# Projection weights in chunks of 512 columns by half the contraction instead of 256 columns by all of it

### What does this kernel compute?

```python
def token_mixer(x, l, P, cache):
    h = rms_norm(x, P['norm_mix'][l])
    z = jnp.einsum('btd,dn->btn', h, P['w_in'][l])      # d = 1024
    a_q, a_k, a_v, b_q, b_k, b_v, b_g, b_lr, c_qkv, c_z, c_b, c_a, gates = jnp.split(z, split_points(), axis=-1)
    ...
    merged = (g_a * jnp.einsum('btc,cd->btd', o_a, wb[0]) + g_b * jnp.einsum('btc,cd->btd', o_b, wb[1])
              + g_c * jnp.einsum('btc,cd->btd', o_c, wb[2]))
    out = jnp.einsum('btd,de->bte', merged, P['w_out'][l])
    return out, (tuple(bufs), s_b, s_c, new_conv)
```

### What does the change do?

A chunk is now 512 columns by half the contraction, still 1 MB, and two chunks together serve four tiles. TensorE waits for both at the first of the four tiles, and both slots are given back when the fourth is done. The ring, the number of loads and the matmuls stay as they were; a row of a load is 2 KB in place of 1 KB.

```diff
             for q in range(CH_PROJ):
-                place(n0 + q, q % RING, (l, "p", 2 * q + 1))
+                place(n0 + q, q % RING, (l, "p", 4 * (q // 2) + 3))
...
                 if n < CH_PROJ:
-                    col = w_in_col(2 * n)
-                    return a["w_in"][l].rearrange("(k p) n -> p k n", p=P)[:, :, col:col + 256]
+                    col, k0 = w_in_col(4 * (n // 2)), 4 * (n % 2)
+                    return a["w_in"][l].rearrange("(k p) n -> p k n", p=P)[:, k0:k0 + 4, col:col + 512]
...
-                k = 2 if src.shape[1] == 2 else KT
-                sp.dma_start(v3(slot_ap(s_), k), src).then_inc(landed[s_], 16)
+                sp.dma_start(v3(slot_ap(s_), src.shape[1]), src).then_inc(landed[s_], 16)
...
             def proj(l, j):
-                n = CH0[l] + j // 2
-                if j % 2 == 0:
+                n = CH0[l] + 2 * (j // 4)
+                if j % 4 == 0:
                     wait_chunk(pe, n)
+                    wait_chunk(pe, n + 1)
                 open_bank(pe, l, "p", j)
-                w = v3(chunk(n), KT)
-                dense((l, "p", j), lambda k: w[:, k, (j % 2) * P:(j % 2 + 1) * P], l)
+                w = [v3(chunk(n + i), 4) for i in range(2)]
+                dense((l, "p", j), lambda k: w[k // 4][:, k % 4, (j % 4) * P:(j % 4 + 1) * P], l)
```

### Where does the old version spend its time?

The page is one execution under the profiler, slowest core; times in us unless marked ns, Lnnn a source line. Parts: engine busy times, 40 slices in busy tenths (PEclk is TensorE's granted clock), DMA queues, the critical chain, the costliest instruction groups (busy, mean ns, idle before and its releaser), DMA issues.

```text
span 2412.5 us, 30981 instructions
## 1 busy us (share of the span) xinstructions
PE 2219.2 (92%) x12694; PEld 1840.0 (76%) x12694; DVE 551.3 (23%) x1188; ACT 403.4 (17%) x831; POOL 122.1 (5%) x206
## 2 busy tenths in 40 slices
PE   6998889899698999898879999888699999999999
PEld 4887767787577888787767878576679778877976
DVE  1423242235221000342343132612300000100100
ACT  1221222221101000131122323200101110110111
POOL 2000000202200000000000010210000000000000
PEclk9999898899699999999989899879799999999999
DMA  9995467778599876573435564635187778769674
GB/s 307 354 359 209 167 231 252 262 272 322 197 315 364 296 295 227 209 249 130 142 133 177 179 214 157 202 115 174 62 288 255 232 261 296 238 233 308 230 249 168
DMA packets 303027, 562.57 MB, mean 233 GB/s; under 512 B 11613, under 2 KB 247233, under 8 KB 302528
## 3 DMA queue, kind: packets, MB, share of 16 engines
q1 hardware_dynamic: 284384, 501.17, 59.7%
q0 software_dynamic: 17904, 57.79, 7.6%
q10 hardware_dynamic: 640, 2.21, 0.3%
HBM read 547.34 MB, written 196.24 MB: 308 GB/s over the span
## 4 chain that ended last, share of the span: by engine, by line
PE 87%; DVE 3%; DMA 3%; ACT 3%; issue 2%; POOL 1%; DVEq 0%; ACTq 0%; POOLq 0%
PE PS L679 32%; PE PS L1185 17%; PE PS L1244 8%; PE PS L750 4%; PE PS L1081 4%; PE PS L1116 3%; PE PS L674 2%; PE PS L1227 2%; PE PS L963 2%; PE PS L1093 2%; PE PS L998 1%; PE PS L743 1%; PE PS L1253 1%; PE PS L1062 1%; DMA ring<-in_w_out 1%
## 5 line engine op out<-in xcount | busy, mean ns | idle before, releaser
L679 PE MATMUL PS<-h,ring 128*128 128x264 f32 x3328 | 794.7, 397 | 4.4 <-DVE h L1663 4.4
L679 PEld LDWEIGHTS PS<-h,ring 128*128 128x128 f32 x3328 | 639.8, 195 | 138.7 <-issue 25.6
L1185 PE MATMUL PS<-z,ring 128*128 128x128 f32 x2560 | 293.5, 276 | 7.7 <-ACT z L1332 7.7
L1185 PEld LDWEIGHTS PS<-z,ring 128*128 128x128 f32 x2560 | 290.0, 193 | 9.2 <-issue 9.2
L1332 ACT COPY z<-PS 128x264 f32<-128x264 f32 (+2 forms) x249 | 107.3, 432 | 1018.3 <-PE PS L679 714.9
L1329 ACT ACTIVATE z<-PS 128x128 f32<-128x128 f32 (+1 forms) x214 | 69.8, 332 | 486.7 <-PE PS L1185 331.9
L1244 PE MATMUL PS<-ring,z 128*128 128x512 f32 x320 | 138.7, 592 | 0.0
L2169 DVE TENSOR_TENSOR z<-z,PS 128x128 f32<-128x128 f32 x112 | 32.2, 288 | 438.1 <-PE PS L1185 438.1
L1185 PE MATMUL PS<-z,arena 128*128 128x128 f32 x1024 | 119.6, 275 | 0.0
L1185 PEld LDWEIGHTS PS<-z,arena 128*128 128x128 f32 x1024 | 116.9, 192 | 0.0
L1244 PEld LDWEIGHTS PS<-ring,z 128*128 128x128 f32 x320 | 60.2, 190 | 72.7 <-issue 72.7
(11 more groups left out here) (284 smaller groups left out, 1934.7 us busy)
## 6 DMA issues: line engine op xcount, KB each, us to landing
out_win_s<-in_cache_win_kv SPq DMA_DIRECT2D x128, 1023.5 KB, 9.2
ring<-in_w_in SPq DMA_DIRECT2D x88, 1024.0 KB, 5.3
ring<-in_moe_w_gate SPq DMA_DIRECT2D x40, 1024.0 KB, 5.7
ring<-in_moe_w_up SPq DMA_DIRECT2D x40, 1024.0 KB, 5.3
ring<-in_moe_w_down SPq DMA_DIRECT2D x40, 1024.0 KB, 5.8
out_win_s<-in_cache_win_kv SPq DMA_DIRECT2D x32, 1022.0 KB, 10.3
arena<-in_cache_win_kv POOLq DMA_DIRECT2D x96, 256.0 KB, 4.0
arena<-in_moe_w_up SPq DMA_DIRECT2D x16, 1024.0 KB, 5.1
```

What stands on the lines that cost most here:

```text
L679: last = mm(bank(*job)[:, 0:T], w(k), h[:, k, :], start=(k == 0), stop=(k == KT - 1))
L1185: last = mm(bank(1, name, i)[:, 0:n], w[:, k, P * (i % 2):P * (i % 2) + P], src[:, k, :], start=(k == 0), stop=(k == KT - 1))
```

### How fast was the old version?

| | |
|---|---|
| time, median of 3 runs | 2415.76 us (2414.73 to 2419.5) |
| the profiled execution: its time, its span | 2414.43 us, 2412.5 us |
| TensorE matmuls busy | 2219.2 us (92% of the span) |
| TensorE weight loads busy | 1840.0 us (76%) |
| VectorE, ScalarE, GpSimd busy | 551.3, 403.4, 122.1 us |
| chain that ended last, TensorE's share | 87% |
| chain that ended last, DMA's share | 3% |
| projection weights | 88 loads in both layers by SyncE, 1024 KB each, median 5.3 us to landing |
| cache copies | 128 of 1023.5 KB, median 9.2 us to landing, and 48 smaller or like them |

### Did it help?

The edit cost 0.71% of the run time.

| | before | after |
|---|---|---|
| time, median of 12 runs each | 2417.39 us | 2434.89 us |
| ratio to before, 95% interval | | 1.0071 [1.0051, 1.009] |
| profiled execution: span | 2412.5 us | 2430.6 us |
| TensorE matmuls busy | 2219.2 us | 2222.8 us |

The account below looks back on a forecast made before the run. TensorE was taken to set the time; nothing to win, waits of 1.6 and 1.5 us and nothing from later loads summed to about +3 us: 2419 us, between 2411 and 2433.

Parts of the forecast that it names:

- TensorE bounds the kernel, and the change adds no work to it: Projection tiles: TensorE sets the time, busy 92% of the span, gapless from 47 to 120 us; its instructions stay untouched.
- Nobody waits for the weights, so there is nothing to win: Whole trace: no TensorE wait names the projection weights, so wider rows speed only unawaited transfers; next to nothing to win.
- A wait of 1.6 us for one chunk, the tenth 1 MB load of layer 0, and 1.5 us for its neighbours: Layer 0 projection: chunk 9 lands 1.6 us after tile 16 needs it; chunks 7 and 11 together add 1.5 us.
- Later loads land in less than the lead of 14.4 us, so nothing is added: Later projection loads: landing median 5.7 us, longest 10.4 us, under the shortest lead of 14.4 us; nothing added.
- The way to slower, 2433 us, each of four groups of tiles waiting 4.3 us for its weights: Projection from tile 8: four groups each wait 4.3 us, queue refilled in four-copy bursts; about 2433 us; slower 0.38.

### Why was the prediction wrong?

The main cause is contention between DMA queues by bursts: giving two slots back at once sends out two weight loads with up to four cache copies, 6 MB in layer 0, in place of 3 MB twice as often. Small transfers of another queue, which TensorE does depend on, land behind them. In the trace, the attention stretch of layer 0 (first score matmul to the first matmul that merges the mixers) grew from 199.8 to 211.6 us and that of layer 1 from 197.0 to 202.6 us: 17.4 of the 18.1 us between the spans. With the new chunks kept but one load and its copies sent every two tiles, and the last slot of a layer held back until the cached values were used, the stretches were 199.7 and 197.3 us and the time was 2418.62 us, 0.13% over before. With the old chunks and only the copies sent in pairs, the loss was 0.66%, close to the 0.71% of the change. Whether the DMA engines or the memory behind them set the limit in a burst, these runs do not separate.

- **TensorE bounds the kernel, and the change adds no work to it: right for the projection tiles only.** Its busy time is 2222.8 us after and 2219.2 before. But at the start of layer 0's attention it stood still before the change too, with one wait of 9.2 us for VectorE, and there the change acted.
- **Nobody waits for the weights, so there is nothing to win: right.** No wait on the projection weights shows in the trace before or after. With the new chunks sent at the old pace, the last slot held back and one more wait of TensorE, the time was that of before, ratio 1.0000 [0.9983, 1.0016].
- **A wait of 1.6 us for one chunk, the tenth 1 MB load of layer 0, and 1.5 us for its neighbours, from the shorter lead (the time from asking for a chunk to its first use): did not come.** The chunk landed at 104.2 us and was needed at 104.3. The landing was foretold to 1.2 us (105.4), in part by luck: the issue at 88.2 us was read from the kernel before, where the slot had come free two tiles earlier and SyncE was still issuing copies; in the change the slot came free just then, and the issue was at 87.8. With TensorE's waits alone in pairs, and each slot given back as before, the same chunk landed at 106.8 us and TensorE stood for 3.24 us. So the step was sound as a risk, and too fine to be priced.
- **Later loads land in less than the lead of 14.4 us, so nothing is added: the step that failed.** It asked only whether TensorE would wait for the weights, and took their landing from the kernel before. After, they landed as late as 17.7 us, over that lead, and still stopped nobody, as mixer steps lie between the tiles. But the same DMA engines also serve GpSimd's queue. The trace of before had the sign of it: TensorE's largest wait on a DMA was for the window caches, 16.9 us on that queue, and VectorE waited 11.26 us for a store of keys just as the attention began. A change that bunches transfers had to be read against those waits. The key and value stores landed after 8.3 in place of 2.8 us (median), and the two waits of TensorE, for the cached values and for VectorE's copies, went from 16.9 to 24.3 us and from 14.5 to 23.8 us, together 16.7 us more. The sum had put these at nothing.
- **The way to slower, 2433 us, each of four groups of tiles waiting 4.3 us for its weights: right in its size, by chance.** It named the bursts of four copies, but put the wait on the weights in the dense stretch, where TensorE has none.

The Trainium skill, "DMA: Bandwidth & Descriptors", section "Queues, rings and completion order", says that each DMA engine takes turns between the queues that have work for it, a packet at a time. The trace agrees as far as it goes: a 256 KB store on the second queue lands after 8.3 us and not after the whole of the 6 MB ahead of it, whose last copy took 22.1 us, and is still three times as slow as the 2.8 us of before, with 3 MB ahead of it. The Trainium skill, "Perfetto Trace Analysis", section "DMA Optimizations", advises larger transfers where DMA is the limit, and says that those under 2 KB carry much overhead each. Here every load is 1 MB before and after and only its rows are wider; sent at the old pace they made no difference to the time that was measured, since TensorE was not waiting for them.

Not explained: between the two attention stretches the change took 4.2 us less than before, a part that took from 745.7 to 755.1 us in the traces of all these kernels (750.2 before). From the merge of layer 1 to the end it took 3.8 us more: two more expert passes at 51.91 in place of 50.29 us (3.2 us), with a granted clock of 0.97 in place of 1.00, and the first 48 expert records at 10.47 in place of 7.74 us, behind an idle stretch 2.2 us shorter. What moved the clock is open. The two parts nearly cancel.

### What carries over to other kernels?

When a change regroups buffers, ask what is issued at the moment they come free, and which transfers of other queues are then in flight with somebody waiting: a load that nobody waits for can still cost time through the engines that it shares. Give slots back one at a time, even where they are used in pairs, and tie bulk copies to that same even pace; around a stage whose small buffers are refilled by DMA, hold them back. A lead that is met by a tenth of a microsecond is neither a wait nor safe: price it as a chance.

### What did the runs show of the hardware?

- Between 440 and 461 us, with 6 MB just issued, the DMA engines moved 364 GB/s at a busy share of 1.01, against 281 GB/s and 0.78 before; the 256 KB stores issued at 440 to 470 us then took a median of 8.3 in place of 2.8 us, though they are on a queue of their own.
- Four cache copies sent together right behind one load delayed those stores as much (9.0 us), at a busy share of 1.04 in the same window: no second load at once was needed for it.
- With loads of 2 KB rows between them, issuing one 1 MB cache copy took SyncE a median of 0.82 us (in pairs) and 0.60 us (one at a time) between 50 and 130 us; with loads of 1 KB rows it took 2.50 and 2.89 us.
- After 3.24 us of idling in a dense stretch, 48 matmul records took 12.39 us in place of 10.95, with a granted clock of 0.88 in place of 1.00 over 106 to 120 us, so the stop cost 3.24 + 1.44 = 4.7 us in all.
